# 96 slots per expert instead of 128, token lists in bf16, and the down bias moved into the initial rows of the sum

**Trace summary.** One profiled execution on the slowest core, in us unless ns is written; L12 is line 12 of the kernel. 1 busy time (PEld: TensorE's weight loads), 2 busy tenths in 40 slices (PEclk: granted clock), 3 DMA queues, 4 the chain that ended last, 5 costly groups with the idle time before them and its releaser, 6 DMA issues.

```text
span 1299.1 us, 18211 instructions
## 1 busy us (share of the span) xinstructions
PE 1236.6 (95%) x5791; PEld 1010.9 (78%) x5856; DVE 1100.9 (85%) x806; ACT 883.1 (68%) x547; POOL 165.8 (13%) x108
## 2 busy tenths in 40 slices
PE   9879999999999999999999999999999999999980
PEld 6757888888888888888888888888888888888860
DVE  4748898888888898888888988888888988888865
ACT  3426777777777777777777777777777777777751
POOL 1120001111111001111111011111110011111112
PEclk8779999999999999999999999999999999999995
DMA  9768999999999999999999999999999999999723
GB/s 358 273 224 300 356 355 344 368 374 355 327 346 396 352 341 375 370 352 353 346 353 368 351 362 352 341 363 357 362 374 342 366 358 349 367 364 330 281 75 137
DMA packets 88121, 435.70 MB, mean 335 GB/s; under 512 B 12911, under 2 KB 14959, under 8 KB 55334
## 3 DMA queue, kind: packets, MB, share of 16 engines
q1 hardware_dynamic: 75824, 414.02, 85.1%
q0 software_dynamic: 8928, 17.02, 5.8%
q10 hardware_dynamic: 3350, 4.44, 1.0%
HBM read 419.90 MB, written 16.01 MB: 336 GB/s over the span
## 4 chain that ended last, share of the span: by engine, by line
PE 93%; DMA 3%; DVE 2%; issue 1%; ACT 0%; SPq 0%; POOLq 0%; ACTq 0%
PE ps_gu L367 18%; PE ps_gu L368 18%; PE ps_gu L370 18%; PE ps_y L393 9%; PE ps_y L391 9%; PE ps_y L397 9%; PE ps_t L346 4%; PE ps_t L412 2%; PE ps_gu L352 2%; PE ps_y L376 1%; DMA xin<-in_x 1%; DMA xg<-h_rows,gidx 1%; DMA acc_rows<-y,sidx 1%; PE ps_y L1219 1%; PE ps_gu L1206 1%
## 5 line engine op out<-in xcount | busy, mean ns | idle before, releaser
L972 DVE TENSOR_TENSOR low<-gu_ring,high 128x2048 fp32r<-128x2048 f32 x260 | 592.5, 2289 | 96.4 <-ACT high L575 96.4
L575 ACT ACTIVATE high<-gu_ring 128x2048 fp32r<-128x2048 f32 x260 | 495.7, 1918 | 189.7 <-PE ps_gu L370 164.7
L367 PE MATMUL ps_gu<-high,xt_high 128*128 128x512 f32 x1024 | 412.6, 403 | 1.8 <-DVE xt_low L1068 1.8
L368 PE MATMUL ps_gu<-low,xt_high 128*128 128x512 f32 x1024 | 401.1, 392 | 0.0
L972 DVE TENSOR_TENSOR low<-wd_ring,high 128x2048 fp32r<-128x2048 f32 x124 | 283.9, 2289 | 32.0 <-ACT high L575 32.0
L575 ACT ACTIVATE high<-wd_ring 128x2048 fp32r<-128x2048 f32 x124 | 238.1, 1920 | 83.7 <-PE ps_gu L370 73.0
L370 PE MATMUL ps_gu<-high,xt_low 128*128 128x512 f32 x1024 | 274.9, 391 | 0.0
L367 PEld LDWEIGHTS ps_gu<-high,xt_high 128*128 128x128 f32 x1024 | 193.1, 189 | 44.7 <-DVE xt_low L1068 3.2
L370 PEld LDWEIGHTS ps_gu<-high,xt_low 128*128 128x128 f32 x1024 | 193.0, 188 | 41.0
L368 PEld LDWEIGHTS ps_gu<-low,xt_high 128*128 128x128 f32 x1024 | 193.4, 189 | 38.1
L391 PE MATMUL ps_y<-high,ht_high 128*128 128x512 f32 x496 | 202.0, 407 | 0.0
(11 more groups left out here) (132 smaller groups left out, 684.9 us busy)
## 6 DMA issues: line engine op xcount, KB each, us to landing
gu_ring<-in_moe_wgu SPq DMA_DIRECT2D x256, 1024.0 KB, 7.5
wd_ring<-in_moe_wd SPq DMA_DIRECT2D x124, 1024.0 KB, 7.4
gu_ring<-in_moe_wd SPq DMA_DIRECT2D x4, 1024.0 KB, 7.9
acc_rows<-z ACTq DMA_DIRECT2D x5, 512.0 KB, 8.7
xin<-in_x SPq DMA_DIRECT2D x4, 512.0 KB, 11.0
h_rows<-h SPq DMA_DIRECT2D x4, 512.0 KB, 4.9
xin<-acc_rows SPq DMA_DIRECT2D x4, 512.0 KB, 5.2
out_rows<-h SPq DMA_DIRECT2D x4, 512.0 KB, 2.6
```

Source lines behind the costliest of these rows:

```text
L367: nc.tensor.matmul(ps_gu[:, n, :], xt_high[:, k, :], high[:, s, cols], start=False, stop=False)
L368: nc.tensor.matmul(ps_gu[:, n, :], xt_high[:, k, :], low[:, s, cols], start=False, stop=False)
L575: nc.scalar.activation(high[:, ring_slot(e, unit), :], raw(e, unit), ACT.Copy).then_inc(high_ready, 1)
L972: nc.vector.tensor_tensor(low[:, s, :], raw(e, unit), high[:, s, :].bitcast(F32), ALU.subtract)\
```

**Starting point.**

| quantity | value |
|---|---|
| time, median of 3 runs | 1302.59 us (1298.72 to 1307.52) |
| profiled execution, its own time | 1301.01 us |
| span of the profiled execution | 1299.1 us |
| busy: TensorE / VectorE / ScalarE / GpSimd | 1236.6 / 1100.9 / 883.1 / 165.8 us |
| chain that ended last | TensorE 93%, DMA 3%, VectorE 2%, issue 1% |
| DMA | 435.70 MB, mean 335 GB/s |
| from 300 to 600 us: TensorE busy, granted clock, DMA busy share, rate | 298.91 us, 1.00, 0.97, 357 GB/s |
| from 50 to 75 us: TensorE busy, granted clock, DMA busy share, rate | 16.00 us, 0.57, 0.46, 172 GB/s |
| from 1260 us to the end: TensorE busy | 1.26 us |

**Computes.**

```python
def _moe(x, router_w, router_b, wgu, bgu, wd, bd):
    xt = x.reshape(t, d)                                   # t = 512, d = 1024
    logits = jnp.einsum('td,ed->te', xt, router_w) + router_b
    top_v, top_e = lax.top_k(logits, TOP_K)                # 4 of 32 experts
    gates = jax.nn.softmax(top_v, axis=-1)
    ...
    def _expert_block(args):
        xb, e = args
        gu = xb @ wgu[e] + bgu[e]
        gate = jnp.minimum(gu[:, :D_EXPERT], SWIGLU_LIMIT)
        up = jnp.clip(gu[:, D_EXPERT:], -SWIGLU_LIMIT, SWIGLU_LIMIT)
        hdn = (up + 1.0) * gate * jax.nn.sigmoid(gate * SWIGLU_ALPHA)
        return hdn @ wd[e] + bd[e]
    ys = ys * row_gate[:, None]
    out = jax.ops.segment_sum(ys, row_tok, num_segments=t + 1)[:t]

# in reference(), for the one layer:
h = _layer_norm(DEEPNORM_ALPHA * h + _pool_mixer(...), ln_g[i, 0], ln_b[i, 0])
h = _layer_norm(DEEPNORM_ALPHA * h + _moe(h, ...), ln_g[i, 1], ln_b[i, 1])
```

**Modification.**

- An expert has 96 slots (S) instead of 128. Gathered rows, hidden rows and transposes have 96 partitions; a transpose has 96 moving columns. An expert with more than 96 tokens would take a further pass with its weights loaded again (before: more than 128).
- The stationary operands of the large matmuls stay 128 columns wide (MC): 32 columns are set to zero once.
- The one-hot matrix and the values are bf16. A token number is two bf16 parts, a gate three; the list has 6 columns, which VectorE sums (`tensor_reduce`).
- The down bias is no longer added per expert. Before the first expert, the gates are transposed, multiplied by the 32 rows of `moe_bd` in float32, and added to the initial rows of the sum (`sum_start` on VectorE). The nine warming matmuls there are gone, and ScalarE no longer scales the initial rows.
- Before the first expert, the token list is made before the gates are normalised.

```diff
+S = 96
+MC = 128
+PARTS = 3
-        hot = sb("hot", [P, NT, P])
+        hot = sb("hot", [P, NT, S], BF16)
-        val = sb("val", [P, NT, 2])
+        val = sb("val", [P, NT, 2 * PARTS], BF16)
...
+        def turn_slots(src):
+            for k in range(KD):
+                last = nc.tensor.transpose(ps_t[:, k // 4, (k % 4) * S:(k % 4 + 1) * S],
+                                           src[:, k * P:(k + 1) * P], ident[0:S, 0:S])
+            return last
...
-        def down_bias(dst=ps_y):
-            for n in range(2):
-                last = nc.tensor.matmul(dst[:, n, :], three16[:], d_bias[:, n * BANK:(n + 1) * BANK],
-                                        start=True, stop=False)
-            return last
...
-                    nc.tensor.matmul(dst[:, n, :], hid_high[:, k, :], high[:, s, at:at + BANK],
-                                     start=False, stop=False)
+                    nc.tensor.matmul(dst[0:MC, n, :], hid_high[:, k, :], high[:, s, at:at + BANK],
+                                     start=(k == 0), stop=False)
...
 # vector
-                nc.vector.tensor_copy(slot_e, listed).then_inc(gidx_ready, 1)
+                nc.vector.tensor_reduce(slot_e, listed, AX.X, ALU.add).then_inc(gidx_ready, 1)
+                index_rows(e)
...
+            def sum_start(t):
+                dve.wait_ge(bias_summed, t + 1)
+                src = (ps_gu[:, 0:2], ps_gu[:, 2:4], ps_y[:], ps_gu[:, 0:2])[t].rearrange("p b n -> p (b n)")
+                nc.vector.scalar_tensor_tensor(out=h1[:, t, :], in0=h1[:, t, :], scalar=ALPHA, in1=src,
+                                               op0=ALU.mult, op1=ALU.add).then_inc(sum_ready, 1)
+            low_part(0, (GU, 0))
+            dve.wait_ge(hot_used, 2)
+            nc.vector.tensor_reduce(slot[0:S, 0, 1:2], listed[:, 1:2, :], AX.X, ALU.add).then_inc(gates_ready, 1)
+            dve.wait_ge(h1_stored, 16 * NT)
+            sum_start(0)
+            low_part(0, (GU, 1))
+            sum_start(1)
+            low_part(0, (GU, 2))
+            sum_start(2)
+            sum_start(3)
...
 # tensor, before the first expert
-            list_slots(listed).then_inc(hot_used, 1)
-            pe.wait_ge(db_landed, 16)
-            warm(WARM_AGAIN)
+            list_first(0).then_inc(hot_used, 1)
+            pe.wait_ge(gates_ready, 1)
+            for t in range(NT):
+                last = nc.tensor.transpose(ps_gu[0:E, 3, t * P:(t + 1) * P], gate[:, t, :], ident)
+            last.then_inc(gates_turned, 1)
+            pe.wait_ge(gate_parts, 2 * PARTS - 1)
+            pe.wait_ge(gidx_ready, 1)
+            list_first(1).then_inc(hot_used, 1)
+            pe.wait_ge(down_rows_landed, 16)
+            pe.wait_ge(gates_copied, 1)
+            pe.wait_ge(place_ready, 1)
+            for t in range(NT):
+                if t == NT - 1:
+                    pe.wait_ge(sum_ready, 1)
+                dst = (ps_gu[:, 0:2], ps_gu[:, 2:4], ps_y[:], ps_gu[:, 0:2])[t]
+                for n in range(2):
+                    last = nc.tensor.matmul(dst[:, n, :], gate_t[:, t * P:(t + 1) * P],
+                                            down_rows[:, n * BANK:(n + 1) * BANK], start=True, stop=True)
+                last.then_inc(bias_summed, 1)
+            pe.wait_ge(gates_ready, 2)
             pe.wait_ge(xg_landed, 16)
             pe.wait_ge(most_ready, 2)
-            turn(ps_t, xg[:]).then_inc(xg_turned, 1)
+            turn_slots(xg[:]).then_inc(xg_turned, 1)
...
 # tensor, iteration(e)
-                if not first:
-                    pe.wait_ge(db_landed, e * 16)
-                    if not (isinstance(e, int) and e == 1):
-                        pe.wait_ge(y_ready, e - 1)
-                    down_bias().then_inc(db_used, 1)
+                if isinstance(e, int) and e == 1:
+                    pe.wait_ge(spare_set, 4)
+                elif not first:
+                    pe.wait_ge(y_ready, e - 1)
...
 # gpsimd, between the first gather and the second
+            pool.wait_ge(logits_done, NT)
+            for part in (xt_high, xt_low):
+                nc.gpsimd.memset(part[:, :, S:MC].bitcast(F32), 0.0).then_inc(spare_set, 1)
+            pool.wait_ge(acc_stored, 16 * (NT + 1))
+            for part in (ht_high, ht_low):
+                nc.gpsimd.memset(part[:, :, S:MC].bitcast(F32), 0.0).then_inc(spare_set, 1)
```

More of the change, by code:

```diff
@@ L35 @@
 GLU_MOST = LIMIT / (1.0 + math.exp(-SWISH * LIMIT))
-SIZES = range(40, 100, 4)
+SIZES = range(40, S, 4)
 BQ = 2 * F // 4
 ABSENT = 4096
-MORE = SEQ // P - 1
+MORE = -(-SEQ // S) - 1
 NX = MORE * E
@@ L211, in trunk @@
         low = sb("low", [P, RING, UW], F32R)
[L212 to L221, removed]
+        xt_high = sb("xt_high", [P, KD, MC], F32R)
+        xt_low = sb("xt_low", [P, KD, MC], F32R)
+        ht_high = sb("ht_high", [P, KD, MC], F32R)
+        ht_low = sb("ht_low", [P, KD, MC], F32R)
+        xt = sb("xt", [P, KD, S])
+        ht = sb("ht", [P, KD, S])
+        glu = sb("glu", [S, F])
+        up = sb("up", [S, F])
+        y = sb("y", [S, D])
+        place_x = sb("place_x", [P, NT, NX])
+        over = sb("over", [1, NX])
+        seq_f = sb("seq_f", [1, NX])
+        slot_x = sb("slot_x", [P, 2])
         ident = cst[:, C_ID:C_ID + P]
@@ L358, in gate_up @@
             for n in range(4):
-                last = nc.tensor.matmul(ps_gu[:, n, :], xt[:, k, :], gu_ring[:, k, n * BANK:(n + 1) * BANK],
+                last = nc.tensor.matmul(ps_gu[0:S, n, :], xt[:, k, :], gu_ring[:, k, n * BANK:(n + 1) * BANK],
                                         start=False, stop=(k == KD - 1))
@@ L381, in down @@
             for n in range(2):
-                last = nc.tensor.matmul(ps_y[:, n, :], ht[:, k, :], wd_ring[:, k, n * BANK:(n + 1) * BANK],
-                                        start=False, stop=(k == KD - 1))
+                last = nc.tensor.matmul(ps_y[0:S, n, :], ht[:, k, :], wd_ring[:, k, n * BANK:(n + 1) * BANK],
+                                        start=(k == 0), stop=(k == KD - 1))
             return last
@@ L526, in _ @@
             largest = sp.value_load(most[0:1, 0:1], min_val=0, max_val=SEQ)
-            with sp.If(largest > P):
+            with sp.If(largest > S):
                 sp.wait_ge(x_tables, 1)
@@ L690, in iteration @@
                         gated().then_inc(glu_ready, 1)
-            act.wait_ge(bias_stored, 32 * NB)
-            act.wait_ge(small_cast, 6)
-            for k in range(RING):
+            act.wait_ge(bias_stored, 16 * NB)
+            act.wait_ge(small_cast, 7)
+            high_part(0, (GU, 0))
+            act.wait_ge(gates_turned, 1)
+            nc.scalar.activation(gate_t[:], ps_gu[0:E, 3, :], ACT.Copy).then_inc(gates_copied, 1)
+            for k in range(1, RING):
                 high_part(0, (GU, k))
-            act.wait_ge(h1_stored, 16 * NT)
+            for t in range(NT - 1):
+                store_sum(t)
             act.wait_ge(ranked, 1)
             act.wait_ge(xg_turned, 1)
[L700 to L704, removed]
+            copy_turned(xt_high[:, :, 0:S], turned_slots).then_inc(xt_high_ready, 1)
+            store_sum(NT - 1)
+            act.dma_start(acc_dram[SEQ:SEQ + P, :], h1[:, 0, :]).then_inc(acc_stored, 16)
             iteration(0)
@@ L756, in _, with gather @@
         def _(pool):
-            nc.gpsimd.memset(d_bias[:], 0.0).then_inc(zeros_set, 1)
-            nc.gpsimd.memset(gu_bias[:], 0.0).then_inc(zeros_set, 1)
+            nc.gpsimd.memset(gu_bias[:, 0:F], 0.0).then_inc(zeros_set, 1)
+            nc.gpsimd.memset(gu_bias[:, F:], 0.0).then_inc(zeros_set, 1)
+            nc.gpsimd.memset(xg[:], 0.0).then_inc(zeros_set, 1)
             pool.sem_inc(y_free, 1)
             last_row, last_sum = pool.to_reg(SEQ - 1), pool.to_reg(SEQ + P - 1)
-            def gather(rows=P):
+            def gather(rows=S):
                 return nc.gpsimd.indirect_dma_start(
@@ L767, in gather, with scatter @@
                     bounds_check=last_row, oob_is_err=False)
-            def scatter(rows=P):
+            def scatter(rows=S):
                 return nc.gpsimd.indirect_dma_start(
@@ L836, in _ @@
             largest = pool.value_load(most[0:1, 0:1], min_val=0, max_val=SEQ)
-            with pool.If(largest > P):
+            with pool.If(largest > S):
                 pool.wait_ge(x_tables, 1)
@@ L998, in _, with one_hot, list_part, index_rows @@
             rs = 4 * NT
+            dve.wait_ge(ranked, 1)
+            nc.vector.scalar_tensor_tensor(out=place[:],
+                                           in0=ps_y[:, 1, 0:NT * E].rearrange("p (t e) -> p t e", t=NT), scalar=1.0,
+                                           in1=chosen[:], op0=ALU.add, op1=ALU.mult).then_inc(place_ready, 1)
+            dve.wait_ge(place_ready, 1)
+            def one_hot(at):
+                return nc.vector.tensor_tensor(
+                    hot[:], at.to_broadcast([P, NT, S]),
```

(90 more changed lines are left out.)

236 lines of the change are left out of this document (94 added, 142 removed).

**Forecast.** The prediction took TensorE's queue of matmuls to bound the experts, with little DMA room; about 1.1 us less per expert, times 31 about 33 us, with the start slightly later and the tail unchanged, gave 1270 us, range 1256 to 1288.

**Effect.** Run time went down by 3.2%.

The changed kernel takes 1260.74 us (median of 4 runs, 1260.33 to 1261.99) against 1302.67 us for the kernel before (4 runs): a ratio of 0.9678, 95% interval 0.9644 to 0.9712, or 42 us less. The span of its profiled execution is 1258.6 us.

What follows compares the result with a forecast made beforehand.

Steps and rivals of the forecast that it cites:

- Its main argument: Experts, about 85 to 1250 us: TensorE never idle, chain all matmuls, so what leaves its queue shortens some 31 experts.
- The sum for an expert: Down bias, list and transposes together: about 1.1 us less per expert, times 31 about 33 us.
- Transposes: Two groups per expert, 0.87 us each: only the moving side shrinks by a quarter; counted 12%, 0.2 us together.
- The list: Each expert's token list, 0.79 us in eight pieces: four in bf16, about 0.4 us less, and 0.1 before the next matmul.
- The down bias: Per expert: 0.9% of the chain, about 0.35 us, goes, with a little of the bf16 to float32r switch.
- The loads followed: Weight loads in the experts: must come 3% faster, near 368 GB/s instead of 357; little DMA room, but expected to follow.
- Before the first expert: Gather starts 1 to 2 us earlier; bias product and VectorE passes take its 10.20 us and 0 to 3 us more.
- The other side: 96-wide operands slow weight loads of transposes and list: 1.8 us more per expert, near 1325 us; slower by over 1%: 0.04.

**Why the prediction was right, and which terms were mis-sized.**

**The main cause.** The kernel became 42 us faster (1302.67 to 1260.74 us, ratio 0.9678) because small matmuls were taken out of a TensorE queue that did not run empty in the experts. The time per expert, from one group of gate/up bias matmuls to the next in the trace, fell from 36.76 to 35.30 us. From the start of the third expert to the start of the last it fell from 1066.2 to 1023.7 us, 42.5 us; the third expert started 2.2 us later, which leaves 40.3 of the 40.5 us between the spans of the two profiled executions (1299.1 and 1258.6 us). Where each part of it lay was shown by putting the parts back into the changed kernel:

| put back into the changed kernel | us per expert | against 35.30 |
|---|---|---|
| float32 list (96 columns) | 35.76 | +0.46 |
| 128 slots | 35.68 | +0.38 |
| two bias matmuls (zeros, no loads) | 35.76 | +0.46 |
| float32 list and 128 slots | 36.35 | +1.05 |
| all three | 36.82 | +1.52 |
| the kernel before | 36.76 | +1.46 |

**The forecast was 1270 us with a range of 1256 to 1288 us; measured were 1260.74 us.** Its main argument held: the chain of waits in the experts is all matmuls, so what leaves TensorE's queue shortens each expert. The sum for an expert was too small, 1.1 us instead of 1.46; 29 times the difference is about 10 us, about what the forecast lies above the measured time. TensorE was not quite as busy as the prediction said (never idle from about 85 us on): in the kernel before it stood still for 1.88 and 1.06 us between the first expert and the second.

**Transposes: the step that was wrong.** The prediction noted that the weight load of a transpose stays at 128 columns while the moving side shrinks by a quarter, and counted half of that quarter, 12%, or 0.2 us per expert, as if the load set half of the pace. The pace fell by the whole quarter: eight transposes took 0.87 us with 128 moving columns and 0.66 us with 96, a ratio of 0.76 beside 96/128 = 0.75. Two groups gave 0.42 us. With 128 slots put back into the changed kernel the group took 0.87 us again. The weight load, which brings the stationary operand into TensorE, did not change, so it did not set half of this pace. From 300 to 1000 us the load of a transpose took 140 ns on average with 128 and with 96 partitions, before and after (the loads overlap each other and the matmuls):

```profile
L346 PEld LDWEIGHTS ps_t<-cst,up 128*128 128x128 f32 x152 | 17.7, 140 | 2.5
...
L364 PEld LDWEIGHTS ps_t<-cst,up 96*128 96x128 f32 x160 | 15.5, 140 | 2.6
```

The Trainium skill ("TensorE: Matmul & The Clock Gate", section "Step-by-step: what each phase is for") says that loading weights takes time by the number of columns, the number of rows not mattering; the trace agrees, 140 ns both times. The partitions of a transpose went from 128 to 96 together with its moving columns, and no run here changes one without the other.

**The list: right mechanism, small size.** The prediction expected the matmuls that make an expert's list of tokens to go from eight float32 pieces to four bf16 ones, and 0.5 us to go with it. They did become four; the chain's piece went from 0.79 to 0.14 us, 0.65 us. With either data type and either number of slots (the columns of the one-hot matrix) the list held the chain for: 0.79 us (float32, 128 columns), 0.60 (float32, 96), 0.14 (bf16, 96), 0.10 (bf16, 128). The float32 list is dearer at 128 columns and the bf16 list cheaper, and that is why the parts put back one by one add to 1.30 us and together to 1.52. The weight loads of the float32 list averaged 191 ns at 128 columns (kernel before) and 164 ns at 96 (changed kernel with the list in float32); that they set its pace is likely, but not shown.

```profile
L412 PEld LDWEIGHTS ps_t<-val,hot 128*128 128x128 f32 x156 | 20.5, 191 | 1.6
...
L426 PEld LDWEIGHTS ps_t<-val,hot 128*96 128x96 f32 x160 | 16.6, 164 | 2.1
```

**The down bias: right.** Forecast 0.35 us and a little for the switch of type; two matmuls of zeros in its place, with no transfer from HBM and no wait for one behind them, cost 0.46 us per expert. With all three parts back, but without the down bias's own transfers and semaphores, the expert took 36.82 us, no less than the 36.76 us before, so these had no part of their own.

**The loads followed.** The prediction asked for near 368 GB/s and saw little room. The window from 300 to 600 us shows 373 GB/s at a DMA share of 0.99 (357 GB/s and 0.97 before), and neither TensorE nor ScalarE waited for a load.

**Before the first expert: mis-sized.** The prediction said that the bias product (gates times down bias, eight float32 matmuls made once) would take the gather's time and 0 to 3 us more, partly paid back because TensorE enters the first expert at a higher clock, and that the gather would start 1 to 2 us earlier. The gather started 1.2 us later (68.33 against 67.15 us), but its rows landed 4.2 us after its start instead of 10.2 us. In the kernels with a part put back it was 4.2 to 4.7 us. The first pair of lines is the kernel before, the second the changed one:

```profile
L764 POOL DMA_INDIRECT xg<-h_rows,gidx x1: 7187/7187/7187, 67.2 to 67.2; - x1
DMA to landing us min/median/max: 10.2/10.2/10.2
...
L759 POOL DMA_INDIRECT xg<-h_rows,gidx x1: 1191/1191/1191, 68.3 to 68.3; - x1
DMA to landing us min/median/max: 4.2/4.2/4.2
```

GpSimd's instruction took 7.19 us before and 1.19 us after. Before, it ran beside VectorE's subtractions for `low` (66.55 to 73.23 us); in the changed kernel it was over before they began at 70.73 us. Whether that is the cause was not tried. So the rows were there at about 72.5 us, and 12 us passed between that and the first transposes at 84.91 us. The product held the chain for 13.94 us, all of it at a granted clock of 0.50 (1.2 GHz). With it left out, the gate/up bias matmuls of the first expert started 6.6 us earlier (79.79 against 86.38 us), so it cost 6.6 us there, and not the 12 us: without it VectorE's queue set the time, though its four passes were shorter then (0.60 us each instead of 1.22). Compared with the kernel before, the first such group starts 86.38 - 79.16 = 7.2 us later, and the start of the third expert only 150.18 - 147.94 = 2.2 us later. TensorE did not enter the first expert at a higher clock, as the prediction had it, but the clock rose sooner: its large matmuls ran at the low clock from 81.82 to 87.06 us in the kernel before and from 88.40 to 89.61 us in the changed one. That is worth about 2 us, an estimate from these times, as a large matmul takes 0.43 us at the low clock and 0.23 us at the high one. Leaving the product out shortened the kernel by about 4 us (ratio 0.9644 against 0.9678; the spans differ by 5.2 us).

**What stays open.** All three parts put back give 36.82 us per expert and the kernel before 36.76; the 0.06 us are not assigned. Why the clock stayed at 1.2 GHz through 14 us of product, and why the gather landed sooner, was not tried.

**The other side.** Slow weight loads with 96-wide operands, the way in which the kernel could have lost time, showed only in one place and small: the bf16 list took 0.14 us at 96 columns and 0.10 us at 128. No expert had over 96 tokens: from the third expert to the last no distance between two experts differs from 35.30 us, and no further pass came after the last one.

**What to carry to other kernels.**

When one engine's queue holds the chain of waits all through a loop, price each small group in it by its piece of the chain, not by its busy time or its share of the work: here groups of 0.4 to 0.9 us in a 37 us iteration were worth 42 us of 1300. Count a small matmul by its own pace as a trace shows it, not by a share of its weight load: a quarter fewer moving columns (and partitions) took a quarter off the transposes, while the list, with two or six moving columns, went by its type and its number of pieces. Put parts back together as well as one by one, since two of them can meet in the same instruction. Work moved ahead of the loop is not free because it is done once: eight float32 matmuls at the low clock took 14 us, and 4 to 5 us of it reached the kernel's time, where the down bias had cost about 0.46 us in each of 32 experts.

**What the runs showed of the hardware.**

- A matmul in bf16 with a stationary operand of 96 columns loads it more slowly than one of 128 columns: 123 ns against 97 ns on average, from 300 to 1000 us. The first row is of the changed kernel, the second of the one with 128 slots.

```profile
L426 PEld LDWEIGHTS ps_t<-val,hot 128*96 128x96 bf16 x76 | 6.3, 123 | 2.7
```

```profile
L426 PEld LDWEIGHTS ps_t<-val,hot 128*128 128x128 bf16 x76 | 3.2, 97 | 5.0 <-issue 5.0
```

  The Trainium skill ("TensorE: Matmul & The Clock Gate", section "Weight-path perf modes — Fast Weight Load (FWL) and DoubleRow") says that the fast weight load is on when there are 128 weights and the type is not FP32. The trace agrees: in bf16 the load of 128 columns is the faster one (97 against 123 ns), and in float32 it is the slower one, 191 ns at 128 columns and 164 ns at 96.

- The granted clock stayed at 0.50 through the 14 us of the bias product, with TensorE busy for all of it, and rose only in the first expert. It was 0.50 from 50 to 60 us too, with TensorE busy for all of the 10 us, mainly with the router's float32 matmuls (32 moving columns, 128 rows) and transposes. The rows are windows of the kernel after (busy us of PE, PEld, DVE, ACT, POOL; granted clock; DMA share; GB/s):

```profile
50.00:60.00 10.00, 10.00 (x50) 10.00 (x49) 5.55 (x25) 3.33 (x3) 0.00 (x0) 0.50 0.88 324
...
71.00:85.00 14.00, 14.00 (x18) 5.20 (x18) 10.05 (x7) 2.19 (x2) 0.00 (x0) 0.50 0.74 251
...
88.00:91.00 3.00, 2.84 (x10) 2.16 (x10) 0.89 (x3) 0.00 (x0) 0.00 (x0) 0.75 0.97 395
91.00:111.00 20.00, 20.00 (x92) 16.48 (x92) 14.10 (x9) 13.44 (x7) 2.64 (x3) 1.00 0.67 224
```

  The product's matmuls use 32 rows of the stationary operand; whether that is the reason was not tried.
